# Attention phase of a hybrid decoder step: q and k turned after P, outputs and recurrence keys before it

## What was changed

Turnings into p_qk are kept in two tables: `turn_in` for q and k, at the half steps where they were, and `turn_out` for outputs and recurrence keys, one half step earlier than before, so all are at even q. In a step TensorE takes scores, sums, `turn_out`, P, `turn_in`; before it took scores, sums, q or k, P, and at the odd q outputs or keys. VectorE copies in the order mask, output, P, q or k; before, mask, q or k, P, and output at the odd q. ScalarE's copy of the ends and the store of the output follow `turn_out`. The copy of the recurrence keys, `kd_evac`, is called in ScalarE's `recur` at q - 3, as before.

```diff
-    turn_qk_at = {}
+    turn_in, turn_out = {}, {}
     for i in range(N_TASK):
-        turn_qk_at[units[4 * i].q - 8] = (i, 1)
-        turn_qk_at[units[4 * i].q - 6] = (i, 0)
-        turn_qk_at[units[4 * i].q + 9] = (i, 2)
+        turn_in[units[4 * i].q - 8] = (i, 1)
+        turn_in[units[4 * i].q - 6] = (i, 0)
+        turn_out[units[4 * i].q + 8] = (i, 2)
     for n, at in t_at.items():
-        turn_qk_at[at + 3] = (n, 3)
...
+        turn_out[at + 2] = (n, 3)
...
+    turn_at = sorted([(q, 0, what) for q, what in turn_out.items()] + [(q, 1, what) for q, what in turn_in.items()])
+    tqk_no = {what: n + 1 for n, (_, _, what) in enumerate(turn_at)}
...
-                    if turn_qk_at.get(q, (0, 0))[1] == 2:
-                        ends_copy(turn_qk_at[q][0])
-                    if turn_qk_at.get(q - 2, (0, 0))[1] == 2:
-                        o_store(turn_qk_at[q - 2][0])
+                    if turn_out.get(q, (0, 0))[1] == 2:
+                        ends_copy(turn_out[q][0])
+                    if turn_out.get(q - 2, (0, 0))[1] == 2:
+                        o_store(turn_out[q - 2][0])
...
-                    if q in turn_qk_at:
-                        i, a = turn_qk_at[q]
+                    if q in turn_out and turn_out[q][1] == 2:
+                        o_move(turn_out[q][0])
+                    if q in turn_p_at:
+                        pT_evac(turn_p_at[q][1])
+                    if q in turn_in:
+                        i, a = turn_in[q]
                         if a == 0:
                             q_evac(i)
-                        elif a == 1:
+                        else:
                             k_evac(i)
-                        elif a == 2:
-                            o_move(i)
-                    if q in turn_p_at:
-                        pT_evac(turn_p_at[q][1])
...
-                    if q in turn_qk_at:
-                        transposes(*turn_qk_at[q])
+                    if q in turn_out:
+                        transposes(*turn_out[q])
                     for x in turn_p_at.get(q, ()):
                         transpose_p(x)
+                    if q in turn_in:
+                        transposes(*turn_in[q])
```

More of the change, by code:

```diff
@@ L441, in project @@
     LAST_Q = max(units[-1].q + 12, LATE + 11)
-    turn_qk_at = {}
+    turn_in, turn_out = {}, {}
     for i in range(N_TASK):
-        turn_qk_at[units[4 * i].q - 8] = (i, 1)
-        turn_qk_at[units[4 * i].q - 6] = (i, 0)
-        turn_qk_at[units[4 * i].q + 9] = (i, 2)
+        turn_in[units[4 * i].q - 8] = (i, 1)
+        turn_in[units[4 * i].q - 6] = (i, 0)
+        turn_out[units[4 * i].q + 8] = (i, 2)
     for n, at in t_at.items():
-        turn_qk_at[at + 3] = (n, 3)
-    assert len(turn_qk_at) == 3 * N_TASK + NT
-    tqk_no = {turn_qk_at[at]: n + 1 for n, at in enumerate(sorted(turn_qk_at))}
+        turn_out[at + 2] = (n, 3)
+    assert len(turn_in) == 2 * N_TASK and len(turn_out) == N_TASK + NT
+    turn_at = sorted([(q, 0, what) for q, what in turn_out.items()] + [(q, 1, what) for q, what in turn_in.items()])
+    tqk_no = {what: n + 1 for n, (_, _, what) in enumerate(turn_at)}
     turned_first = {what: [sum(1 for i, a in tqk_no if a == kind and tqk_no[i, a] < n) for kind in range(4)]
                     for what, n in tqk_no.items()}
-    tqk_free = {what: (at + 1) // 2 for at, what in turn_qk_at.items()}
+    tqk_free = {what: (q + 1) // 2 for q, _, what in turn_at}
     def turn_with(chunk, half):
```

## The program it belongs to

```python
# attention, per group (window, dilation), in blocks of 128 queries with their own and the previous key block
s = einsum('bnqhd,bnkhd->bnhqk', qb, kk)
m = max(where(mask, s, -inf)); p = exp(s - m); den = sum(p)
o = einsum('bnhqk,bnkhd->bnqhd', p / den, vv); lse = m + log(den)
# recurrence, per chunk
qe = q_ * exp(b_); ke = k_ * exp(-b_); kd = k_ * exp(b_last - b_)
o = where(causal, qe @ ke.T, 0) @ v_ + qe @ state
state = exp(b_last) * state + kd.T @ v_
```

## Baseline

| what | value |
|---|---|
| time, median of 3 runs | 2406.16 us (2405.24 to 2408.9) |
| the profiled execution | 2415.95 us, span 2414.2 us |
| TensorE busy | 2279.2 us, 94% of the span |
| VectorE busy | 1708.3 us, 71% |
| ScalarE busy | 806.2 us, 33% |
| mean granted TensorE clock | 0.979 |
| 1720 to 1800 us: TensorE, VectorE, ScalarE busy | 76.05, 64.12, 52.50 us of 80 |

### Profiler output for the unedited kernel

One profiled execution on the slowest core, in us unless ns is written; L12 is line 12 of the kernel. 1 busy time (PEld: TensorE's weight loads), 2 busy tenths in 40 slices (PEclk: granted clock), 3 DMA queues, 4 the chain that ended last, 5 costly groups with the idle time before them and its releaser, 6 DMA issues. The chain is left out here.

```text
span 2414.2 us, 36166 instructions
## 1 busy us (share of the span) xinstructions
PE 2279.2 (94%) x12996; PEld 1839.5 (76%) x12996; DVE 1708.3 (71%) x3345; ACT 806.2 (33%) x1705; POOL 277.2 (11%) x455
## 2 busy tenths in 40 slices
PE   6999999987999999999999998889899897999998
PEld 4887878866788888888878886667777646888887
DVE  5855767856775688888868886778888757655653
ACT  4332221112223422222122233676767524122221
POOL 1000011221210012212121220001010010000000
PEclk8999999998999999999999999899999999999999
DMA  8999999999996666888787797665555398434431
GB/s 255 244 278 319 274 287 276 254 248 244 298 268 213 202 197 225 271 257 265 253 249 241 250 322 262 216 211 191 174 194 170 113 293 327 160 128 170 154 148 70
DMA packets 271184, 553.40 MB, mean 229 GB/s; under 512 B 33392, under 2 KB 60480, under 8 KB 268896
## 3 DMA queue, kind: packets, MB, share of 16 engines
q1 hardware_dynamic: 200688, 358.77, 44.1%
q0 software_dynamic: 58000, 166.36, 26.5%
q10 hardware_dynamic: 12320, 25.96, 2.8%
HBM read 442.60 MB, written 191.50 MB: 263 GB/s over the span
## 5 line engine op out<-in xcount | busy, mean ns | idle before, releaser
L1633 PE MATMUL b_acc<-b_whi,a_hi 128*128 128x512 f32 x1792 | 706.4, 394 | 28.5 <-ACT b_u L1062 15.1
L1635 PE MATMUL b_acc<-b_whi,a_lo 128*128 128x512 f32 x1792 | 701.3, 391 | 0.0
L1634 PE MATMUL b_acc<-b_wlo,a_hi 128*128 128x512 f32 x1792 | 701.2, 391 | 0.0
L1633 PEld LDWEIGHTS b_acc<-b_whi,a_hi 128*128 128x128 f32 x1792 | 338.7, 189 | 101.3 <-ACT b_u L1062 15.5
L1045 ACT CAST b_whi<-b_w 128x2048 fp32r<-128x2048 f32 (+1 forms) x127 | 228.6, 1801 | 546.3 <-PE b_acc L1635 380.8
L1635 PEld LDWEIGHTS b_acc<-b_whi,a_lo 128*128 128x128 f32 x1792 | 338.5, 189 | 71.5
L1634 PEld LDWEIGHTS b_acc<-b_wlo,a_hi 128*128 128x128 f32 x1792 | 338.8, 189 | 68.9
L1295 DVE TENSOR_TENSOR b_wlo<-b_w,b_whi 128x2048 fp32r<-128x2048 f32 (+1 forms) x127 | 273.1, 2151 | 83.1 <-ACT b_whi L1045 82.9
L1089 ACT ACTIVATE c_sm<-c_sm,c_ends 128x256 f32<-128x256 f32 (+1 forms) x384 | 172.4, 453 | 9.5 <-DVE c_ends L1436 9.5
L1436 DVE CUSTOM_DVE_ANT_0 c_sm<-c_p_s,c_mask 128x256 f32<-128x256 f32 (+1 forms) x384 | 117.1, 361 | 39.3 <-PE c_p_s L1722 38.6
L970 POOL DMA_DIRECT2D a_x<-tm x188 | 107.2, 574 | 285.9 <-DVE sT L1402 217.5
(11 more groups left out here) (373 smaller groups left out, 3477.3 us busy)
## 6 DMA issues: line engine op xcount, KB each, us to landing
b_w<-t SPq DMA_DIRECT2D x64, 1024.0 KB, 8.1
t<-in_w_in POOLq DMA_DIRECT2D x48, 1024.0 KB, 10.9
b_w<-in_w_in SPq DMA_DIRECT2D x47, 1024.0 KB, 8.0
a_x<-tm POOLq DMA_DIRECT2D x167, 256.0 KB, 6.8
tm<-b_st SPq DMA_DIRECT2D x128, 256.0 KB, 7.0
b_ck<-in_cache_kv_w POOLq DMA_DIRECT2D x96, 256.0 KB, 5.1
c_qk<-tm SPq DMA_DIRECT2D x96, 256.0 KB, 3.6
t<-t POOLq DMA_DIRECT2D x16, 1024.0 KB, 12.3
```

Source lines behind the costliest of these rows:

```text
L1633: nc.tensor.matmul(out, stat_hi, mov_hi, start=first, stop=False)
L1634: nc.tensor.matmul(out, stat_hi, mov_lo, start=False, stop=False)
L1635: return nc.tensor.matmul(out, stat_lo, mov_hi, start=False, stop=last)
```

## Expected

TensorE, near full in the attention phase and idling mostly for bank p_qk, was taken as the bound. Net 1.76 us for each of 16 tiles, 28 us, less 3 us, gave 2431 us, range 2416 to 2445; slower had 0.87.

## On the chip

Run time went up by 2.2%.

The changed kernel took 2461.28 us (median of 4 runs, 2460.41 to 2464.16) against 2407.53 us: a ratio of 1.0216, 95% interval 1.0193 to 1.0238, or 53.8 us slower. Slower was forecast, but by 25 us, with a range that ended at 2445.

A forecast was written before the change was run, and what follows sets the result against it.

The forecast's parts named there:

- q would wait for the keys' copy: Attention phase, bank p_qk: q, right behind P, waits for ScalarE's late copy of the recurrence's keys, 2.42 us per tile.
- the outputs' waits would move to q and k: Turnings into p_qk: the 15.0 us idle ahead of turning outputs moves to q and k instead of going.
- the keys' own wait: Recurrence keys' wait for q's copy, 0.66 us per tile, goes; net loss 1.76 us for each of 16 tiles, 28 us.
- VectorE's catching up: With one key block, exponentials are shorter and VectorE catches up in the stalls: 3 us taken off the loss.
- a wait costs its own length: Attention phase: each tile priced by waits alone, 2.42 us added, 0.66 us gone; TensorE in order, so all behind moves.
- The other side: Stalls fill time VectorE and ScalarE need anyway; keys' 10.5 us and part of outputs' 15.0 go: about 2392 us; faster 0.08.

## Afterwards

### Why the prediction was wrong in size and right about the wait

The main cause of the 53.8 us is that the recurrence's keys were turned ahead of P while ScalarE's copy of them stayed behind the four exponentials of the step. q, which uses the same bank (p_qk) next, was put right behind P and so had to wait for it: 40.0 us in all, and after many of these waits TensorE ran at half clock for a while. With the copy of the keys alone moved ahead of the copy of P, and everything else of the change kept, the kernel took 2409.89 us against 2403.15 us for the kernel before (ratio 1.0016, interval 0.9999 to 1.0034), where the change as made had a ratio of 1.0216 and, measured once more, 1.0231.

- **That q would wait for the keys' copy in each of 16 tiles, 2.42 us a time: right.** The changed kernel shows 40.0 us of such waits in 16 tiles, 2.5 us each, and one of 2.66 us in the step that the estimate was taken from.
- **That the outputs' waits would move to q and k and not go: right.** Before, outputs waited 15.0 us and q and k 3.7; after, outputs 0.0, and q and k 14.3 + 2.3 us beside the waits for the keys.
- **That the keys' own wait of 0.66 us a tile would go, leaving 28 us net, 25 with VectorE's catching up: mis-sized.** The keys still wait 3.8 us in all, before 10.5, now for the scaling of the keys. P waits 6.6 us for exponentials, before 1.2. No catching up shows: all idle of TensorE in the phase grew by 34 us. With 34 us in place of 25 the forecast would have been 2440 us, still within its range.
- **That a wait costs its own length and nothing more: the step that failed.** The sum took every matmul at its old duration. In the changed kernel the granted clock fell to 0.50 (1.2 GHz) at ten of the 16 waits, so that the same 1200 matmuls of the scores took 100.4 us and not 93.2, and with the other groups 24 us went to longer matmuls. When 15 useless transposes were put into each wait, the clock over the phase went from 0.95 to 1.00 and the kernel from 2464.35 to 2449.1 us, on the same chip. So of the loss some 15 us (by that run) to 24 us (by the longer matmuls) is the clock, and the added idle of 34 us is the rest.
- **The other side, that the stalls fill time which VectorE and ScalarE need anyway: did not happen.** In this phase TensorE's order ties the engines together: while q waited, VectorE waited too, 2.60 us for q in one step, and ScalarE 4.06 us in the next one until P was turned (2.34 us before).

What stays open is the exact split. With the waits filled the kernel was still 40 us above the kernel before, 6 us more than the added idle; the transposes put in take about that much more of TensorE than the idle time that they replaced (85.2 us of idle and filling against 79.2 us of idle). And 34 + 24 us are some 3 us more than the phase grew (54.9 us).

### What to carry to other kernels

When a producer is moved ahead in one engine's order, move the consumer that frees its buffer ahead in the other engine's order too: a copy that stayed where it was, harmless with half a step of slack, became a wait of 2.5 us in each of 16 tiles. And when a change adds idle time to TensorE, price it twice: by its length, and by the matmuls behind it, which here ran at half clock after many of these waits and added some 15 to 24 us to 34 us of idle.

### What the hardware showed that I had not expected

In a phase in which TensorE is otherwise nearly always busy, the granted clock fell from 1.00 to 0.50 as one wait of 2.66 us ended (at 1810.62 us), though TensorE had been busy for 0.81 us or more of each of the four microseconds before it, and was at 1.00 again at 1814. Not every such wait was followed by a fall: behind another of 2.66 us, which ended at 1746.85 us, the clock stayed at 1.00. A kernel that did more on TensorE in the same waits, 240 useless transposes, was 15.3 us faster than one that idled in them.
